# Attention's V made for four head pairs at once, with the out-projection moved behind q

## The edit

V is projected for four pairs (512 columns) at once: the tokens' columns of `Hh`/`Hl` are the stationary operand and the weights the moving one, so V comes out with tokens on the partitions, in six banks, and needs no transposes. The tiles at shifted token offsets, which `turn_v` made, are now copied by eight transfers. The first block stands in the memory phase where V of the first pair stood; the others stand at the ends of steps 4, 8 and 12, behind `apply_v`. In the steps without an out-projection `apply_v` now comes behind z instead of before it. The out-projection moves to the odd steps 3 to 13, behind q, so its additions on VectorE fall between and behind the two halves of `norm`. z has two buffers, and in the last step `turn_p` stands between the two spans of k. Two of the three residual loads move to the end.

```diff
+        class ValueBlock:
+            def __init__(self, place):
+                self.tiles = [place(3840 + 512 * i, 512) for i in range(8)] + [place(9200 + 512 * i, 512) for i in range(2)]
+                self.tokens = [0, P] + [NP_ + P * i for i in range(4)]
+                self.banks = [A[3], A[4], A[5], DB[0], DB[1], A[2]]
...
+            def shift(self, sp, g):
+                v = self.tiles
+                sp.wait_ge(self.taken, 6 * (g + 1))
+                for dst, low, high, at in ((6, 2, 3, 64), (7, 3, 4, 64), (8, 4, 5, 64), (9, 0, 1, 96)):
+                    sp.dma_start(v[dst][0:P - at, :], v[low][at:P, :]).then_inc(self.shifted, 16)
+                    sp.dma_start(v[dst][P - at:P, :], v[high][0:at, :]).then_inc(self.shifted, 16)
...
+            def tensor(self, pe, g, last_bank=None):
+                for j in range(4):
...
+                    for t in range(NT):
...
+                        tok = slice(self.tokens[t], self.tokens[t] + P)
+                        for k in range(2):
+                            for p, (x, y) in enumerate(((Hh, wh), (Hl, wh), (Hh, wl))):
+                                mm = pe.matmul(self.banks[t][:, :], x[:, 2 * j + k, tok], y[:, k, :],
+                                               start=(j == 0 and k == 0 and p == 0), stop=(j == 3 and k == 1 and p == 2))
...
             def out_after(n):
-                return n % 2 == 0 and 2 <= n < LAST - 1 or n == LAST
+                return n % 2 == 1 and 3 <= n < LAST
+
+            def block_after(n):
+                return n % 4 == 0 and n > 0
...
             # vector, step
                     scores(n)
                     if n < LAST:
-                        norm(n)
+                        norm(n, (0,))
+                    if out_after(n + 1):
+                        U["dve"].next()
+                        dve_out_tiles(dve, 0, (0, 1))
+                    if n < LAST:
+                        norm(n, (1,))
+                    if out_after(n + 1):
+                        dve_out_tiles(dve, 0, (2, 3, 4, 5))
+                        dve_out_tiles(dve, 1, range(NT))
...
             # tensor, step
-                    if n:
-                        pe_dense(pe)
                     pe_dense(pe)
-                    if prev:
-                        turn_p(n - 1)
-                    pe_dense(pe)
-                    if prev:
-                        apply_v(n - 1)
-                    turn_v()
                     if n == LAST:
+                        pe_dense(pe, between=lambda: turn_p(n - 1))
+                        apply_v(n - 1)
...
+                    if out_after(n):
+                        pe.wait_ge(max_ready, 2 * n)
+                        pe_out(pe)
+                        turn_p(n - 1)
+                        pe_dense(pe)
+                        apply_v(n - 1)
+                        pe_dense(pe)
                     else:
                         pe_dense(pe)
                         if prev:
-                            if out_after(n):
-                                pe_out(pe)
-
-                            pe.wait_ge(gated, n)
-                        score(n)
+                            turn_p(n - 1)
+                        pe_dense(pe)
+                        if prev:
+                            apply_v(n - 1)
+                        if block_after(n):
+                            values.tensor(pe, n // 4)
+                    if prev:
+                        pe.wait_ge(gated, n)
+                    score(n)
```

More of the change, by code:

```diff
@@ L516, in __call__, with load, scalar @@
                 return self.r(*dims)
+        class ValueBlock:
[3 more added lines that the diff above has]
+                self.banks = [A[3], A[4], A[5], DB[0], DB[1], A[2]]
+                self.done, self.taken, self.shifted = (sem("n_v_" + x) for x in ("done", "taken", "shifted"))
+                self.of_unit = [2, 6, 3, 7, 8, 5, 0, 9, 1]
+            def load(self, sp, g):
+                for j in range(4):
+                    load_unit(sp, na_w_in[0, j * 256:(j + 1) * 256, N_V + g * 512:N_V + (g + 1) * 512]
+                              .rearrange("(k p) c -> p k c", p=P), 2)
+            def shift(self, sp, g):
[4 more added lines that the diff above has]
+                    sp.dma_start(v[dst][P - at:P, :], v[high][0:at, :]).then_inc(self.shifted, 16)
+            def scalar(self, act, g):
+                for _ in range(4):
+                    U["act"].next()
+                for t in range(NT):
+                    if t < NT - 1:
+                        act.wait_ge(self.done, (NT - 1) * g + t + 1)
+                    else:
+                        act.wait_ge(unit_done, U["act"].value + 2)
+                    act.activation(self.tiles[t], self.banks[t][:, :], ACT.Copy).then_inc(self.taken, 1)
+            def tensor(self, pe, g, last_bank=None):
+                for j in range(4):
+                    u, s = U["pe"], U["pe"].k % 2
+                    pe.wait_ge(w_ready, u.value + 3)
+                    wh = Wh[:, s, :].rearrange("p (k c) -> p k c", k=2)
+                    wl = Wl[:, s, :].rearrange("p (k c) -> p k c", k=2)
+                    for t in range(NT):
+                        if j == 0 and t == 1:
+                            pe.wait_ge(out_added, OF["pe"].value + 2)
+                        if j == 0 and t == 3:
+                            pe.wait_ge(dense_free, HF["pe"].value + 2)
+                        if j == 0 and t == NT - 1 and last_bank is not None:
+                            last_bank()
+                        tok = slice(self.tokens[t], self.tokens[t] + P)
[3 more added lines that the diff above has]
+                                               start=(j == 0 and k == 0 and p == 0), stop=(j == 3 and k == 1 and p == 2))
+                        if t == NT - 1:
+                            mm.then_inc(unit_done, 1)
+                        elif j == 3:
+                            mm.then_inc(self.done, 1)
+                    u.next()
@@ L598, in memory_phase @@
                     order += [f"q{h + 1}"]
-            order += (["v_next"] if pre is None else ["pre3"]) + ["out3"] * 2
+            order += (["v_block"] * 4 if pre is None else ["pre3"]) + ["out3"] * 2
             def halves(units):
-                return sum(1 if u == "k" else 0 if u == "v" or u[:3] == "out" else 2 for u in units)
+                return sum(1 if u == "k" else 0 if u[0] == "v" or u[:3] == "out" else 2 for u in units)
             k_halves = half0 + halves(order[:8])
@@ L694, in sync @@
                 else:
-                    load_f(sp, w_in, slice(N_V, N_V + P))
+                    place.v.load(sp, 0)
                 load_out(sp, L, slice(INNER + 768, INNER + 1024))
@@ L819, in scalar @@
                 else:
-                    act_take(act, [lambda b: act.activation(place.vF[:, 0:NP_], b[:, 0:NP_], ACT.Copy),
-                                   lambda b: act.activation(place.vF[:, NP_:T], b[:, 0:NS], ACT.Copy)], between=last_high)
+                    last_high()
+                    place.v.scalar(act, 0)
                 for _ in range(2):
@@ L1010, in tensor @@
                         mm.then_inc(mixed, 1)
-                pe_dense(pe)
+                if pre is not None:
+                    pe_dense(pe)
+                else:
+                    place.v.tensor(pe, 0, lambda: pe.wait_ge(gate_ready, 12))
+                    pe.wait_ge(place.v.taken, 3)
                 pe_out(pe)
@@ L1811, in attention_phase @@
             heads, w_in = place.heads, na_w_in[0]
-            qF, kF, z, y = (place(o, T) for o in (768, 1536, 2304, 3072))
-            vF = place.vF = place(0, T)
+            qF, kF, y = (place(o, T) for o in (768, 1536, 3072))
+            z = [place(0, T), place(2304, T)]
+            values = place.v
             last_hi, last_lo = [place.mix[:, 1, :], place.mix[:, 2, :]], [place.mix[:, 0, :], place.mix_low[:, :]]
-            V_FROM = [NP_ + t for t in (0, 64, 128, 192, 320, 384)] + [0, 96, 128]
-            vT = place(3840, len(V_FROM), P)
             B = [(0, 0, 256, NP_ + 128, NP_ + 64, 0, 3), (0, 256, 256, NP_ + 256, NP_ + 192, 0, 4),
@@ L1838, in attention_phase @@
             gain, junk = place(13120, D), place(14144, D)
-            (bm_ready, scored, max_ready, prob_ready, prob_normed, p_turned, pT_ready, pv_done,
-             v_turned, v_taken, gated, hi_ready) = (
+            (bm_ready, scored, max_ready, prob_ready, prob_normed, p_turned, pT_ready, pv_done, gated, hi_ready) = (
                 sem("n_" + x) for x in (
                     "bm_ready", "scored", "max_ready", "prob_ready", "prob_normed", "p_turned", "pT_ready",
-                    "pv_done", "v_turned", "v_taken", "gated", "hi_ready"))
+                    "pv_done", "gated", "hi_ready"))
+            gain_landed = sem("n_gain_landed")
             bias_landed = [sem("n_bias_landed0"), sem("n_bias_landed1")]
@@ L1866, in steps, with load_res @@
                 end()
```

(110 more changed lines are left out.)

## The program it belongs to

```python
def na_branch(h, mem_n, w_in, rpb, w_mem_kv):
    proj = h @ w_in                      # (tokens, 1024) @ (1024, columns of z, q, k, v, q_mem)
    z, q, k, v, q_mem = jnp.split(proj, [...], axis=-1)
    o = neighbourhood_attention(q, k, v, rpb)   # 32 heads of 64; a window of rows x 16 columns
    m = memory_attention(q_mem, mem_n, w_mem_kv)
    return jnp.concatenate([o, m], axis=-1) * jax.nn.silu(z)

# neighbourhood_attention, for one row of the grid:
    s = einsum('bqhd,bjkhd->bhqjk', qr, kb) + bias   # outside the window: -inf
    p = softmax(s)
    o = einsum('bhqjk,bjkhd->bqhd', p, vb)
# then, in the encoder:
    x = x + rmsnorm(na_branch(...) @ w_out, post_g)
```

## The kernel as it stood

| | |
|---|---|
| time, median of 3 runs | 2208.9 us (2206.07 to 2211.7) |
| the profiled execution's own time, and its span | 2209.02 us, 2207.3 us |
| granted TensorE clock, mean | 0.995 of full speed |
| TensorE busy | 2143.0 us, 97% |
| weight loads (beneath the matmuls) | 1844.6 us, 84% |
| VectorE, ScalarE, GpSimd busy | 49%, 33%, 42% |
| DMA, mean | 82 GB/s |

### Profiler output for the unedited kernel

One profiled execution on the slowest core, in us unless ns is written; L12 is line 12 of the kernel. 1 busy time (PEld: TensorE's weight loads), 2 busy tenths in 40 slices (PEclk: granted clock), 3 DMA queues, 4 the chain that ended last, 5 costly groups with the idle time before them and its releaser, 6 DMA issues.

```text
span 2207.3 us, 32147 instructions
## 1 busy us (share of the span) xinstructions
PE 2143.0 (97%) x13322; PEld 1844.6 (84%) x13322; DVE 1084.7 (49%) x1685; ACT 731.7 (33%) x1674; POOL 929.3 (42%) x623
## 2 busy tenths in 40 slices
PE   7999999999999999999999999999999999999997
PEld 6888887888888888887788887888888888888885
DVE  4103333687887888797711233324343334334236
ACT  4123122344352444343322121232323334242343
POOL 4533332333433333234753333644444445454444
PEclk9999999999999999999999999999999999999999
DMA  5221212334222232234441111422121222212211
GB/s 191 86 69 51 59 48 80 125 95 121 87 98 75 77 105 77 91 104 162 131 134 50 56 48 56 131 68 66 57 66 57 57 66 57 75 49 71 61 49 67
DMA packets 216397, 180.58 MB, mean 82 GB/s; under 512 B 23387, under 2 KB 188539, under 8 KB 216251
## 3 DMA queue, kind: packets, MB, share of 16 engines
q1 hardware_dynamic: 216251, 178.52, 26.1%
HBM read 168.71 MB, written 12.21 MB: 82 GB/s over the span
## 4 chain that ended last, share of the span: by engine, by line
PE 49%; DVE 3%; issue 1%; ACT 1%; DMA 0%; POOL 0%; DVEq 0%; POOLq 0%
PE bank L214 30%; PE bank L264 8%; PE bank L2186 2%; PE bank L2201 2%; PE bank L944 2%; PE bank L2176 2%; PE bank L970 1%; PE bank L2163 1%; DVE acc L855 1%; PE bank L1008 1%; DVE acc L859 1%; DVE acc L849 0%; DMA R<-macc_dram 0%; PE bank L2243 0%; PE bank L440 0%
## 5 line engine op out<-in xcount | busy, mean ns | idle before, releaser
L214 PE MATMUL bank<-Hh,Wh 128*128 128x256 f32 (+1 forms) x2192 | 752.7, 343 | 8.2 <-ACT R L1141 5.1
L188 POOL TENSOR_SCALAR Wh<-Wraw 128x1024 fp32r<-128x1024 f32 x217 | 247.8, 1142 | 1200.9 <-issue 810.4
L214 PE MATMUL bank<-Hl,Wh 128*128 128x256 f32 (+1 forms) x2192 | 738.4, 337 | 0.0
L214 PE MATMUL bank<-Hh,Wl 128*128 128x256 f32 (+1 forms) x2192 | 737.2, 336 | 0.0
L191 POOL TENSOR_TENSOR Wl<-Wraw,Wh 128x1024 fp32r<-128x1024 f32 x217 | 553.1, 2549 | 18.1
L214 PEld LDWEIGHTS bank<-Hh,Wh 128*128 128x128 f32 x2192 | 416.6, 190 | 58.9 <-issue 13.4
L214 PEld LDWEIGHTS bank<-Hh,Wl 128*128 128x128 f32 x2192 | 416.0, 190 | 44.2
L214 PEld LDWEIGHTS bank<-Hl,Wh 128*128 128x128 f32 x2192 | 416.7, 190 | 41.0 <-issue 1.9
L298 DVE TENSOR_TENSOR acc<-bank,acc 128x512 f32<-128x512 f32 x240 | 164.9, 690 | 171.5 <-PE bank L264 170.5
L264 PE MATMUL bank<-Wh,Mh 128*128 128x512 f32 x528 | 209.8, 397 | 12.8 <-DVE acc L298 12.8
L264 PE MATMUL bank<-Wh,Ml 128*128 128x512 f32 x528 | 207.0, 392 | 0.0
(11 more groups left out here) (236 smaller groups left out, 2744.0 us busy)
## 6 DMA issues: line engine op xcount, KB each, us to landing
Wraw<-in_na_w_in_dram SPq DMA_DIRECT2D x80, 512.0 KB, 3.7
Wraw<-in_ssd_w_in_dram SPq DMA_DIRECT2D x57, 512.0 KB, 4.0
Wraw<-in_w_out_dram SPq DMA_DIRECT2D x48, 512.0 KB, 3.5
R<-acs_dram SPq DMA_DIRECT2D x16, 1536.0 KB, 6.2
Wraw<-in_w_mem_kv_dram SPq DMA_DIRECT2D x32, 512.0 KB, 3.8
R<-gs_dram SPq DMA_DIRECT2D x32, 128.0 KB, 3.5
macc_dram<-acc SPq DMA_DIRECT2D x1, 3072.0 KB, 9.1
R<-macc_dram SPq DMA_DIRECT2D x6, 512.0 KB, 4.6
```

Of the source, the lines that this page charges most:

```text
L188: pool.tensor_scalar(Wh[:, s, :], Wraw[:, s, :], 1.0, 1.0, ALU.mult, ALU.mult).then_inc(pool_c, 1)
L214: mm = pe.matmul(DB[h.k % 2][:, 0:t1 - t0], w[:, k, :], x[:, k, t0:t1], start=(k == 0 and i == 0), stop=(k == KC - 1 and i == 2))
```

## Expected

TensorE was taken to bound the attention phase, so the change was worth work removed less waits opened: 2208.9 - 20 + 8.5 + 16 + 3.5 = 2217 us, predicted between 2199 and 2224.

## Measured

The kernel now needs 0.86% more time.

The changed kernel takes 2225.78 us (median of 4 runs, 2224.61 to 2229.34) against 2207.49 us for the kernel before in the same comparison: 1.0086 times as long, 95% interval 1.0068 to 1.0104. It is 18 us slower. The forecast was 2217 us, 8 us over the 2208.9 us from which the prediction started; 2225.78 lies above its range.

The account below looks back on a forecast made before the run.

Parts of the forecast that it names:

- wait inside six out-projections: Out-projections behind q: tile 4 waits for VectorE's addition of tile 2 behind the second norm; 2.7 us each, 16 us in all.
- Removed work: TensorE in the attention phase: nine transposes a pair go, 18.1 us, and wider V matmuls save 2.2 us; together 20 us.
- The scores' wait for the gate: Steps 1, 2, 6, 10 and 14: scores directly behind apply_v wait for the gate; 1.7 us five times, 8.5 us.
- The last step's wait for the norm: Last step: turn_p's second half is ready 12.5 us behind the scores, the norm ends at 15.8; 3.3 us lost.
- The forecast's way to the other side: Out-projection: additions keep pace because the second norm comes earlier or runs shorter; the 16 us vanish, time 2201 us.

## Afterwards

### Why the prediction was right in direction and too small

The main cause of the slowdown is the wait inside six out-projections, behind the second half of the softmax's norm on VectorE, and the half-speed matmuls behind that wait: 26.0 of the 37.7 us that the new waits cost, against 20.7 us of work removed. With only that half of the norm spread among the out-projection's additions, the kernel took 2209.68 us, 0.7 us over the kernel before, where the change was 18.3 us over it.

- **Removed work: right.** Some 20 us were forecast, 18 from the transposes and 2 from wider matmuls. The block of four V takes 32.86 us where 32.8 were forecast. A step without out-projection or block should get 9.47 us shorter than its 42.34 us; with the wait for the gate taken away it took 33.10 us, 9.24 shorter. The profiles' spans are 17.0 us apart and the new waits below add 8.2 + 26.0 + 3.5 = 37.7 us, which leaves 20.7 us of removed work.
- **The scores' wait for the gate: right in size** (8.5 us forecast; 1.64 us in each of five steps, 8.2). Taking it away was a different matter: with `apply_v` moved between the two spans of z the waits vanished and the kernel took 2227.84 us, no less than with them. While TensorE waited, VectorE got the low part of the mix out of the way of the maxima; without the wait the five steps won 7.1 us, and three out-projections and the last step lost 9.6.
- **The last step's wait for the norm: right** (3.3 us worked out, 3.5 entered in the sum, 3.5 measured).
- **The wait inside six out-projections: its length was right, its price was not, and this is the step that failed.** The fifth tile (tile 4, counted from 0) must wait until VectorE has added tile 2, behind the second half of the norm. 2.7 us a step and 16 us in all were forecast, and the tile does start 2.66 us late. But the sum priced the wait as lost time alone, with the clock full behind it. In five of the six steps the granted clock fell behind the wait, to a mean of 0.57 over the next 4 us: eight matmuls started 0.43 us apart instead of 0.23, another 1.6 us a step. The six steps lose 2.98 + 5 x 4.60 = 26.0 us instead of 16, and that term covers the whole miss: 2217 + 10.0 = 2227.0, measured 2225.8. Shown by a run: with eleven unused matmuls put into each of these waits, the tile as late as ever, the clock stayed full there, the five steps got 7.6 us shorter, and the kernel stood 9.7 us over the kernel before instead of 18.3.

0.427 us for 512 columns is 1.2 GHz and 0.228 is near 2.4 GHz, so the clock fell to the lower of its two levels. The Trainium skill, "TensorE: Matmul & The Clock Gate", section "What's actually happening", says that a gate halves the array's clock when the array has been idle and opens it again under work; the trace agrees (0.427 against 0.228 us). Not every wait lowers it: the one of the first out-projection, equally long (2.51 us idle against 2.50), left it at 1.00, and so did the waits for the gate, 1.6 us each. The last step's wait of 3.1 us left it full in the changed kernel and lowered it in the run with the unused matmuls. Which waits are hit is left open here.

The forecast's way to the other side, that the additions keep pace, did not happen by itself. Brought about by spreading the norm, it gave 2209.68 us, not the 2201 worked out for it: the six steps still took 1.2 us each more than they should, 0.7 of that as waits for additions in one of them, and the last step took 1.6 us more than in the changed kernel.

### What to carry to other kernels

On a kernel bound by TensorE, price a new wait twice: its length alone, and with the matmuls behind it at half speed, since the clock may fall; here 2.66 us of waiting cost a step 2.98 us where the clock stayed full and up to 4.63 where it fell. Before accumulations are moved beneath other work of the engine that drains them, set the longest stretch of that engine's other work against the depth of the banks (two tiles, 2.7 us here, against 3.7 us of norm), break that stretch up, and look at what makes it long. A wait that is covered at one place must be followed on to the next one: it may have been giving another engine the time that it needs.

### What the runs showed of the hardware

- The second half of the norm is six operations in 3.70 us, but they are not alike. In step 5 of the changed kernel the first one took 2.55 us, from 0.03 us before the second operation of GpSimd's split to 0.15 us behind that one's end; the other five, later, took 0.29 to 0.34 us each:

```profile
1640.66 2.55 DVE L2146 TENSOR_SCALAR R<-R 128x256 f32<-128x256 f32 x1
1640.69 2.37 POOL L191 TENSOR_TENSOR Wl<-Wraw,Wh 128x1024 fp32r<-128x1024 f32 x1
```

  With the norm spread, an operation on 160 columns took 1.82 us beneath the split and 0.29 behind it. The kernel before shows the same, one operation of 2.48 us in its 3.64 us of norm, so the forecast's length of the wait held this already. The low part of the mix takes 0.96 us alone and 3.10 us when it starts at 1712.64 beneath the split's second operation, here in the run with `apply_v` between the spans of z:

```profile
1711.43 1.04 POOL L188 TENSOR_SCALAR Wh<-Wraw 128x1024 fp32r<-128x1024 f32 x1 [10.45 <-issue]
1712.56 2.37 POOL L191 TENSOR_TENSOR Wl<-Wraw,Wh 128x1024 fp32r<-128x1024 f32 x1
```

  GpSimd ends at 1714.93 and VectorE 0.81 us later, at 1715.74: VectorE seems to have stood still and then to have worked at its own speed. The Trainium skill, "SBUF — State Buffer", section "Who interferes with whom", says that VectorE and GpSimd share a pair of ports that one of them holds for a whole instruction; these times agree. By these rows about 2.2 us (2.55 less 0.34) of the 3.70 us that the norm kept the banks waiting seems to have been VectorE standing still during GpSimd's split. That is an estimate: no run moved the split.
- An idle stretch of TensorE of the same length may or may not lower its clock, in one execution: five of the six waits of 2.5 us in the changed kernel's out-projections did.
